# Normalising q and k of the first token tile between the two tiles' sums of squares

### What is the reference?

```python
def rmsnorm(x, g):
    y = x * lax.rsqrt(jnp.mean(x * x, axis=-1, keepdims=True) + EPS)
    return y * g
...
def mixer(...):
    proj = h @ w_in
    ...
    q = (rmsnorm(cq, g_q_a) @ w_uq).reshape(b, s, N_HEADS, 96)
    kv = (rmsnorm(ckv, g_kv_a) @ w_ukv).reshape(b, s, N_HEADS, 128)
    k_nope, v = kv[..., :64], kv[..., 64:]
    k = concatenate([k_nope, broadcast(k_pe)], axis=-1)       # 64 + 32 columns
    q = rmsnorm(q, g_qn)
    k = rmsnorm(k, g_kn)
    q = concatenate([q[..., :64], rope(q[..., 64:], positions)], axis=-1)
    k = concatenate([k[..., :64], rope(k[..., 64:], positions)], axis=-1)
    o = block_attention(q, k, v)
    ...
```

### What does the change do?

The loop over the two tiles becomes two helpers, and the product of the first tile with its rstd is issued between the first tile's mean squares and the second tile's sums. The second tile's product stays at the head of its own turn in the later loop. The product of the first tile is no longer followed by a wait of its own (`link`). The instructions and their sizes are the same.

```diff
--- before.py
+++ after.py
@@ -1306,16 +1306,28 @@
                 def of_tile(v, t):
                     return v[:, t * 2 * NH:(t + 1) * 2 * NH]
 
-                for t in range(T):
+                def heads_of(t):
+                    return qk[:, t].rearrange("p a h d -> p (a h) d")
+
+                def qk_mean_squares(t):
                     ve.wait_ge(*qk_squares(l, t + 1))
                     nc.vector.tensor_reduce(of_tile(rstd, t), sq[t], AX.X, ALU.add).then_inc(qk_reduced.sem, 1)
                     ve.wait_ge(*qk_reduced(l, t + 1))
                     mean_square(of_tile(mean_sq, t), of_tile(rstd, t), DH).then_inc(ms_ready.sem, 1)
+
+                def norm_heads(t):
+                    ve.wait_ge(*rstd_ready(l, 4 + t))
+                    return nc.vector.tensor_tensor(heads_of(t), heads_of(t),
+                                                   of_tile(rstd, t).unsqueeze(2).broadcast_to([P, 2 * NH, DH]), ALU.mult)
+
+
+                qk_mean_squares(0)
+                norm_heads(0)
+                qk_mean_squares(1)
                 for t in range(T):
-                    ve.wait_ge(*rstd_ready(l, 4 + t))
-                    flat = qk[:, t].rearrange("p a h d -> p (a h) d")
-                    link(nc.vector.tensor_tensor(flat, flat, of_tile(rstd, t).unsqueeze(2).broadcast_to([P, 2 * NH, DH]),
-                                                 ALU.mult))
+                    flat = heads_of(t)
+                    if t:
+                        link(norm_heads(t))
                     if l == 0 and t == 0:
                         ve.wait_ge(*late_loaded(0, 16 * 5))
                     for a in range(2):
```

### What does the profiler show before the change?

The page is one execution under the profiler, slowest core; times in us unless marked ns, Lnnn a source line. Parts: engine busy times, 40 slices in busy tenths (PEclk is TensorE's granted clock), DMA queues, the critical chain, the costliest instruction groups (busy, mean ns, idle before and its releaser), DMA issues.

```text
span 736.0 us, 8985 instructions
## 1 busy us (share of the span) xinstructions
PE 680.1 (92%) x3322; PEld 455.6 (62%) x3322; DVE 366.8 (50%) x735; ACT 155.2 (21%) x371; POOL 38.4 (5%) x35
## 2 busy tenths in 40 slices
PE   1999998999999999989879999899999999998985
PEld 0677787888746864434336878788875686443432
DVE  2211355768668874255262031867664387525525
ACT  1202241322102242111131112223210224201111
POOL 1000030002011000000000001200200000000000
PEclk9999999999999999999999999999999999999999
DMA  8999332689798977999999253367899437799994
GB/s 262 370 345 401 147 122 106 229 342 356 293 399 329 385 281 263 405 402 394 390 366 389 98 201 115 115 228 285 348 349 407 153 116 226 240 405 401 394 389 174
DMA packets 81607, 213.81 MB, mean 290 GB/s; under 512 B 7374, under 2 KB 16660, under 8 KB 76440
## 3 DMA queue, kind: packets, MB, share of 16 engines
q1 hardware_dynamic: 78432, 211.57, 76.9%
q10 hardware_dynamic: 3128, 1.63, 0.9%
HBM read 212.13 MB, written 1.05 MB: 290 GB/s over the span
## 4 chain that ended last, share of the span: by engine, by line
PE 69%; DMA 10%; DVE 8%; SPq 7%; issue 2%; ACT 2%; POOL 1%; DVEq 0%; ACTq 0%; POOLq 0%
PE psum L1817 25%; PE psum L2232 9%; SPq L630 6%; DMA ring<-in_w_e_up 4%; DMA ring<-in_w_ada 4%; PE psum L1893 4%; PE psum L2083 4%; PE psum L2147 4%; PE psum L1767 4%; PE psum L2096 3%; PE psum L2261 3%; PE psum L2042 2%; PE psum L1938 2%; DVE work L1363 2%; PE psum L2274 2%
## 5 line engine op out<-in xcount | busy, mean ns | idle before, releaser
L1817 PE MATMUL psum<-hT,ring 128*128 128x256 f32 x768 | 170.4, 380 | 0.0
L1817 PEld LDWEIGHTS psum<-hT,ring 128*128 128x128 f32 x768 | 146.3, 191 | 20.8 <-issue 0.8
L2232 PE MATMUL psum<-ring,work 128*32 128x512 f32 (+2 forms) x480 | 96.2, 614 | 11.9 <-DMA ring<-in_w_e_up 11.8
L2232 PEld LDWEIGHTS psum<-ring,work 128*32 128x32 f32 (+2 forms) x480 | 31.5, 132 | 73.4 <-issue 65.1
L1817 PE MATMUL psum<-work,ring 128*128 128x256 f32 x256 | 56.2, 380 | 1.9 <-DVE work L1347 1.1
L2083 PE MATMUL psum<-ring,work 128*128 128x512 f32 (+1 forms) x160 | 56.2, 508 | 1.4 <-DMA ring<-in_w_o 1.4
L1767 PE MATMUL psum<-ident,work 128*128 128x128 f32 (+3 forms) x266 | 40.5, 283 | 15.4 <-DVE work L1335 3.6
L1817 PEld LDWEIGHTS psum<-work,ring 128*128 128x128 f32 x256 | 48.4, 190 | 10.1 <-DVE work L1347 2.0
L2261 PE MATMUL psum<-ring,work 128*32 128x512 f32 (+2 forms) x256 | 51.3, 597 | 2.1 <-ACT work L1043 1.1
L1767 PEld LDWEIGHTS psum<-ident,work 128*128 128x128 f32 (+3 forms) x266 | 30.5, 141 | 35.2 <-issue 16.5
L1363 DVE SCALAR_TENSOR_TENSOR work<-ring,c_act,work 128x2048 f32<-128x2048 f32 x21 | 49.6, 2361 | 2.3 <-DMA ring<-in_w_ada 2.0
(11 more groups left out here) (246 smaller groups left out, 751.6 us busy)
## 6 DMA issues: line engine op xcount, KB each, us to landing
ring<-in_w_ada SPq DMA_DIRECT2D x20, 2048.0 KB, 9.2
ring<-in_w_in SPq DMA_DIRECT2D x12, 2048.0 KB, 10.9
ring<-in_w_e_down SPq DMA_DIRECT2D x16, 1024.0 KB, 12.9
ring<-in_w_e_gate SPq DMA_DIRECT2D x64, 256.0 KB, 6.5
ring<-in_w_e_up SPq DMA_DIRECT2D x64, 256.0 KB, 7.2
ring<-in_w_e_down SPq DMA_DIRECT2D x32, 512.0 KB, 11.7
ring<-in_w_e_gate SPq DMA_DIRECT2D x28, 512.0 KB, 9.6
ring<-in_w_e_up SPq DMA_DIRECT2D x28, 512.0 KB, 10.7
```

The source lines that it names most:

```text
L1817: ins = nc.tensor.matmul(psum[:, b, m * S:(m + 1) * S], w[:, q, a + m * P:a + (m + 1) * P], src[:, q, :], start=q == 0, stop=q == k - 1)
L2232: ins = nc.tensor.matmul(psum[k * width:(k + 1) * width, 4 + i % 2, :] .rearrange("p (g n) -> p g n", g=2), hE[:, q, i * P + k * width:i * ...
```

### What were the times without the change?

| | us |
|---|---|
| median of 3 runs | 738.78 |
| lowest and highest | 737.6 and 741.21 |
| the profiled execution: its time | 737.78 |
| the profiled execution: its span | 736.0 |
| TensorE matmul (PE) busy | 680.1 (92%) |
| VectorE (DVE) busy | 366.8 (50%) |
| ScalarE (ACT) busy | 155.2 (21%) |
| GpSimd (POOL) busy | 38.4 (5%) |
| PE's share of the chain that ended last | 69% |

### Faster or slower?

The edit saved 0.9% of the run time.

| | before | after |
|---|---|---|
| median, 11 runs each | 740.58 us | 733.78 us |
| lowest and highest | 737.6 and 742.56 | 731.93 and 736.98 |
| profiled execution: time | 737.78 | 731.93 |
| profiled execution: span | 736.0 | 730.0 |

The ratio of after to before is 0.991, with a 95% interval of 0.989 to 0.9929. Of 740.58 us that is 6.7 us saved, between 5.3 and 8.1. The eight further runs of before put its median 1.8 us above the 738.78 of the first three.

The account below looks back on a forecast made before the run. The prediction took VectorE's chain to end PE's wait for the heads, with GpSimd's second power the last wait after the change. Savings of 0.75 + 1.2 = 1.95 us gave 738.78 - 1.9 = 736.9 us, between 735.0 and 739.0.

Parts of the forecast that it names:

- VectorE's chain: Before the turned heads in each layer: second tile's sums, then both tiles' normalising and rotating, end last while PE idles 1.8 us.
- the first tile's product fits into VectorE's idle time: One 1.75 us product per layer moves there; it delays layer 0's second sums by 0.45 us, layer 1's not at all.
- The power: GpSimd's second-tile power, again 4.27 us, becomes the last wait in both layers; savings of 0.75 and 1.2 us.
- VectorE alone: Second tile's product, without the wait for GpSimd's power: VectorE ready at 110.05 in layer 0 and 465.5 in layer 1.
- an idle PE: PE's wait for the turned heads, 1.8 us once per layer; neither predicted saving exceeds it.
- Nearly all should reach the end: After the heads PE leads the chain of waits, so nearly all of the 1.95 us saved shortens the kernel.
- The starting point: The time of the kernel before, 738.78 us, from which the forecast subtracted 1.9 us.
- 3.7 us, more than both layers can give: Whole kernel: faster by over 0.5% would need 3.7 us, beyond both layers' possible saving; chance 0.07.

### Why was the prediction wrong: the direction held, the size was under a third?

The main cause of the measured 6.7 us (5.3 to 8.1) is TensorE's 1.8 us wait for the turned heads in each layer, which the new order ends. Ending it pays twice: 3.24 us because the attention starts earlier, and some 1.6 to 3.0 us because the granted clock no longer falls behind it. The second figure comes from two kernels whose heads came no earlier than before and in which the wait was filled with matmuls. With the new order kept and the heads held back by one more product on VectorE the kernel took 741.14 us beside 741.13 for the kernel before: all of the gain was gone.

**Where the work goes.** The prediction said that VectorE's chain ends PE's wait and that the first tile's product fits into VectorE's idle time at a cost of 0.45 us to the second sums of layer 0. That held, and the cost was 0.31. The second sums of layer 0 started 1.50 us behind the start of their squares in before (102.14 to 103.64) and 1.81 us in after (102.47 to 104.28), a delay of 0.31 us; in layer 1 there was none.

**The power, first mis-sized term.** The prediction took GpSimd's second power to last 4.27 us in its new place, as in the old, and let it end last: 0.75 and 1.2 us saved. It lasted 3.48 us in both layers and ended before VectorE was ready, so the heads came 1.47 and 1.77 us earlier, 3.24 in all and not 1.95. The prediction's own figure for VectorE alone, ready at 110.05 and 465.5 in place of 111.31 and 467.27, would have given 1.26 and 1.77. The length of the power went with what it overlapped: 2.90 us beside an idle VectorE, 4.27 when it starts beside the 1.75 us product, 3.48 when it starts beside the gains of 0.92 us each, with at most 0.01 us of spread over the eight profiles. Why it is so was not tested. The Trainium skill, GPSIMD Engine Reference, section 8 (Key points), says that GpSimd shares its SBUF interfaces with VectorE and meets contention with VectorE instructions that have two SBUF inputs. By that rule the trace agrees, as all of these have two, and it adds that the delay is not the same beside each of them.

**The clock, the term that was not in the sum.** The prediction counted an idle PE as idle time only and put what the clock does behind the wait at nothing. This is the step that placed the outcome outside its range. With the 3.24 us of earlier heads alone, 738.78 would have become 735.5 us, still inside. In the trace of before the clock was 0.50 from 119 to 121 us, right behind the wait, and the first scores took 1.92 us instead of 1.03; up to the last scores of layer 0 that cost 1.7 us against an execution with the same wait and no fall (111.7 us from the first latents, against 110.0). A kernel with the wait filled and no fall took 110.0 us too, so the filling does nothing else there. A fall in layer 1, seen when only layer 0 had the new order, cost 3.0 us (140.2 against 137.2 us over the same stretch of that layer). Falls followed 2 of 6 waits of 1.8 us or more, and none of 10 that were at most 0.41 us or filled. With PE's wait filled by four matmuls that nobody reads, and the heads no earlier, the kernel before was 1.6 us faster (3.3 faster to 0.1 slower); the changed kernel, with its heads held back by a further product of VectorE and the same four matmuls, was 3.0 us faster than before (1.7 to 4.2). Over all their executions the kernels before with the wait filled, by four and by seven matmuls, had 2.2 and 2.4 us more of full-speed time granted (standard errors 0.8 and 0.5). The Trainium skill, TensorE: Matmul & The Clock Gate, Part 1, tells of two clock levels, 1.2 and 2.4 GHz, set by how busy the engine has been, and calls the rise at a kernel's start "run-variable". The granted clock here was 1.00 ahead of the fall and 0.50 in it, which agrees on the two levels, and the fall too varied from run to run: one kernel's wait is followed by a fall and the same wait elsewhere is not.

**The rest of the path.** "Nearly all should reach the end" held in the one pair of profiles: between the heads of layer 1 and the output's store the shift went from 4.97 to 5.02 us.

**The starting point.** The prediction subtracted from the 738.78 us of three runs; eleven gave 740.58. From there a sum of 3.24 and 2.3, the mean of the two fillings, leads to 735.0 beside the measured 733.78.

**Range and chances.** The bound "3.7 us, more than both layers can give" was idle time alone, and it left the outcome a chance of 0.07. It fell with the clock.

What stays open: heads and filling together explain 4.8 to 6.2 us of the 6.7 (3.24 and 1.6 or 3.0). What remains lies within the intervals, and no run tells whether it is anything. The share of executions in which the clock falls is known from six waits only. Two falls in six, at 1.7 and 3.0 us, would be worth 1.6 us over the two waits of an execution, by estimate. The filling of the kernel before, taken alone, is not clear of noise.

### What carries over to other kernels?

Price a wait of TensorE twice: its length, and the clock behind it. Look at the granted clock of the windows right after the wait, and expect the fall in some executions only, so that one profile without it proves nothing. If the wait can't be ended, a few matmuls that nobody reads may be worth their place, provided that they end before the operands come; and a GpSimd instruction's length has to be taken beside the VectorE instruction that it will really overlap.

### What did the runs show of the hardware?

- A wait of 1.8 us and a second of 0.68 us, in a stretch in which PE was else busy, were followed by a fall of the clock to 0.50 at two places of the six at which such a wait was left open, in two profiles of four. Added up over their windows, the two falls kept back 1.7 and 3.4 us of full-speed time, and cost 1.7 and 3.0 us.
- One matmul of 128x256 in f32 counts as two instructions in the trace and took 0.43 us of PE's time (32 instructions for 16 matmuls, 0.216 us each). A filling must be sized by that.
- GpSimd's power of 128x16 elements: 2.90, 3.48 or 4.27 us, by what VectorE does at the time.
- The same beginning of the program spread by 4 us between executions: the first latents were normalised at 72.3 to 76.3 us in the eight profiles. Differences of spans between single profiles have to be taken from a point behind that.
